# Other homes for four intermediates of the token mixer, four expert weight loads issued at other points, and a scatter moved in the last expert

**Trace summary.** One profiled execution on the slowest core, in us unless ns is written; L12 is line 12 of the kernel. 1 busy time (PEld: TensorE's weight loads), 2 busy tenths in 40 slices (PEclk: granted clock), 3 DMA queues, 4 the chain that ended last, 5 costly groups with the idle time before them and its releaser, 6 DMA issues.

```text
span 1152.3 us, 16178 instructions
## 1 busy us (share of the span) xinstructions
PE 1095.2 (95%) x6390; PEld 481.0 (42%) x6392; DVE 317.8 (28%) x742; ACT 197.2 (17%) x384; POOL 54.6 (5%) x104
## 2 busy tenths in 40 slices
PE   8999999999999999999999999999999999999997
PEld 7877776333333333333333333333333333333334
DVE  2364564322222222222221222222222222222223
ACT  3233322212111111111111101111111111111124
POOL 8004220000000000000000000000000000000000
PEclk9999999999999999999999999999999999999999
DMA  9712349999999999999999999999999999999971
GB/s 338 243 44 77 94 162 431 420 428 428 429 428 428 428 428 428 428 428 429 428 428 427 428 427 428 428 429 428 428 428 428 430 428 428 428 429 428 427 312 38
DMA packets 42929, 432.26 MB, mean 375 GB/s; under 512 B 5588, under 2 KB 9032, under 8 KB 17800
## 3 DMA queue, kind: packets, MB, share of 16 engines
q1 hardware_dynamic: 42184, 430.11, 89.3%
q10 hardware_dynamic: 704, 1.58, 0.4%
HBM read 430.62 MB, written 1.05 MB: 375 GB/s over the span
## 4 chain that ended last, share of the span: by engine, by line
PE 56%; DMA 41%; issue 1%; ACT 1%; DVE 1%; SPq 0%; DVEq 0%; ACTq 0%
PE ps L1305 52%; DMA ring<-in_w_dram 32%; DMA ka<-in_w_dram 5%; DMA bkv<-in_w_dram 3%; PE ps L1987 1%; PE ps L1893 1%; PE ps L1971 0%; DMA xb<-in_x_dram 0%; PE ps L1821 0%; PE ps L1441 0%; ACT bu L689 0%; SPq L320 0%; SPq L317 0%; PE ps L1594 0%; DVE t L1021 0%
## 5 line engine op out<-in xcount | busy, mean ns | idle before, releaser
L1305 PE MATMUL ps<-ring,ay 128*64 128x512 f32 x1024 | 241.9, 616 | 32.9 <-DMA ring<-in_w_dram 31.9
L1305 PE MATMUL ps<-ring,gqk 128*64 128x512 f32 x1024 | 224.4, 596 | 5.4 <-DMA ring<-in_w_dram 5.2
L1217 DVE COPY t<-ps 128x512 f32<-128x512 f32 x32 | 22.1, 692 | 494.5 <-PE ps L1305 494.5
L1305 PEld LDWEIGHTS ps<-ring,ay 128*64 128x64 f32 x1024 | 70.8, 140 | 179.4 <-issue 130.4
L1305 PEld LDWEIGHTS ps<-ring,gqk 128*64 128x64 f32 x1024 | 73.7, 138 | 152.9 <-issue 144.5
L1305 PE MATMUL ps<-ring,bu 128*128 128x256 f32 (+1 forms) x256 | 88.7, 494 | 0.3 <-DVE bu L1271 0.3
L795 ACT ACTIVATE t<-ps 128x512 f32<-128x512 f32 x32 | 19.1, 598 | 382.4 <-PE ps L1305 382.4
L1305 PE MATMUL ps<-bu,ring 128*128 128x256 f32 (+2 forms) x352 | 68.2, 360 | 1.2 <-DVE bu L873 1.2
L1305 PE MATMUL ps<-yb,ohgt 64*128 64x512 f32 x264 | 65.6, 615 | 0.8 <-ACT yb L810 0.8
L1305 PEld LDWEIGHTS ps<-bu,ring 128*128 128x128 f32 (+1 forms) x352 | 58.7, 186 | 10.4 <-DMA ring<-in_w_in_dram 1.4
L1305 PEld LDWEIGHTS ps<-ring,bu 128*128 128x128 f32 x256 | 46.7, 190 | 32.3 <-issue 28.8
(11 more groups left out here) (370 smaller groups left out, 780.6 us busy)
## 6 DMA issues: line engine op xcount, KB each, us to landing
ring<-in_w_dram SPq DMA_DIRECT2D x126, 2048.0 KB, 24.9
lg<-in_w_dram SPq DMA_DIRECT2D x16, 2048.0 KB, 25.8
bkv<-in_w_dram SPq DMA_DIRECT2D x16, 2048.0 KB, 30.3
ka<-in_w_dram SPq DMA_DIRECT2D x16, 2048.0 KB, 27.3
bu<-in_w_dram SPq DMA_DIRECT2D x16, 2048.0 KB, 28.7
ring<-in_w_in_dram SPq DMA_DIRECT2D x5, 2048.0 KB, 19.8
ring<-in_w_out_dram SPq DMA_DIRECT2D x8, 512.0 KB, 3.7
ring<-in_w_ple_gate_dram SPq DMA_DIRECT2D x4, 1024.0 KB, 26.8
```

The source lines that it names most:

```text
L1217: dve.tensor_copy(HS[:, 512:1024].rearrange("p (j q) -> p j q", j=4), bank(5).rearrange("p (q j) -> p j q", j=4)).then_inc(hs1, 1)
L1305: return pe.matmul(out_, lhs, rhs, start=start, stop=stop, skip_group_check=shared)
```

**Starting point.**

| | before |
|---|---|
| median of 3 runs | 1153.5 us (1153.19 to 1154.71) |
| the profiled execution | 1154.12 us, span 1152.3 us |
| PE / DVE / ACT busy | 95% / 28% / 17% of the span |
| granted TensorE clock, mean | 0.989 |
| HBM traffic | 430.62 MB read, 375 GB/s over the span |
| DMA, 260 to 1100 us | 428 GB/s |
| chain that ended last | PE 56%, DMA 41% |

**Computes.**

```python
def moe(u, w_router, b_router, w1, b1, w2, b2):        # w1 (32,1024,2048), w2 (32,1024,1024)
    logits = (xf @ w_router + b_router)
    top_v, top_i = lax.top_k(logits, TOP_K)
    gates = jax.nn.softmax(top_v, axis=-1)
...
    def expert_block(args):
        hgl = xb @ w1[e] + b1[e]
        x_glu = jnp.minimum(hgl[:, :D_FF], SWIGLU_LIMIT)
        x_lin = jnp.clip(hgl[:, D_FF:], -SWIGLU_LIMIT, SWIGLU_LIMIT)
        act = (x_lin + 1.0) * (x_glu * jax.nn.sigmoid(SWIGLU_ALPHA * x_glu))
        return (act @ w2[e] + b2[e]) * w_b[:, None]

def reference(x, ...):
    u = rmsnorm(h, norm_mix[i])
    proj = u @ w_in[i]
    h = h + jnp.concatenate([y_rw, y_gla], axis=-1) @ w_out[i]
    h = h + moe(rmsnorm(h, norm_ffn[i]), ...)
    h = h + jax.nn.sigmoid(rmsnorm(h, norm_ple[i]) @ w_ple_gate[i]) * (p[i] @ w_ple[i])
    return rmsnorm(h, norm_final)
```

**Change tried.** W and U0 of the RWKV group (WM, U0) move from slot 10 to XB, the read-out factors (REFF) and the transitions (GTS) from slot 11 to T34 and AY. SyncE's loads ahead of the loop get another order and other conditions: w2's second chunk of expert 0 (`load_w2(0, 1)`) stands behind gg_ps, the first (`load_w2(0, 0)`) is one load instead of four pieces that wait for each other, the chunks of expert 1 and 0 into LG, the ring and BKV stand ahead of the second load of x, which now waits for o_ps since XB is in use longer, and the chunk into BU is loaded in two halves. In the last expert's first product (`final`) TensorE does the second-last scatter before k = 2 and turns the one-hot matrix before k = 4; both stood in the last second stage.

```diff
-        WU = slot(10).rearrange("p (w t h d) -> p w t h d", w=2, t=TT, h=NH)
-        WM, U0 = (slot(10)[:, 1024 * i:1024 * (i + 1)].rearrange("p (t c) -> p t c", t=TT) for i in range(2))
-        REFF = slot(11)[:, 0:1024].rearrange("p (t h w) -> p t h w", t=TT, h=HP)
-        GTS = slot(11)[:, 1024:2048].rearrange("p (c h w) -> p c h w", c=2, h=HP)
+        WU = XB[:, :].rearrange("p (w t h d) -> p w t h d", w=2, t=TT, h=NH)
+        WM, U0 = (XB[:, 1024 * i:1024 * (i + 1)].rearrange("p (t c) -> p t c", t=TT) for i in range(2))
+        REFF = T34[:, 1024:2048].rearrange("p (t h w) -> p t h w", t=TT, h=HP)
+        GTS = AY[:, 0:1024].rearrange("p (c h w) -> p c h w", c=2, h=HP)
...
+            sp.wait_ge(gg_ps, 2)
+            load_w2(0, 1)
             sp.wait_ge(go_ps, 2)
-            for n in range(4):
-                if n:
-                    sp.wait_ge(landed_2[0], 16 * n)
-                cs = slice(1024 * n, 1024 * (n + 1))
-                sp.dma_start(W2B[0][:, cs], w2_v[0, 0, 0][:, cs]).then_inc(landed_2[0], 16)
-            sp.wait_ge(landed_2[0], 64)
-            sp.wait_ge(wu_ps, 2)
+            load_w2(0, 0)
+            sp.wait_ge(y_gla, 1)
+            load_w1(1, 1, 0)
+            sp.wait_ge(bv_ok, 1)
+            sp.wait_ge(reff_ps, 1)
+            sp.wait_ge(o_ps, 2)
+            load_w1(0, 0, 1)
+            load_w1(1, 1, 3)
             for t in range(TT):
                 sp.wait_ge(x_in, 16 * (t + 1))
                 sp.dma_start(XB3[:, t, :], x[0, P * t:P * (t + 1), :]).then_inc(x_in, 16)
-            sp.wait_ge(reff_ps, 1)
-            sp.wait_ge(y_gla, 1)
-            load_w1(1, 1, 0)
-            load_w1(0, 0, 1)
-            sp.wait_ge(bv_ok, 1)
-            load_w1(1, 1, 3)
-            sp.wait_ge(o_ps, 3)
-            load_w2(0, 1)
             sp.wait_ge(ovar, 3)
...
             load_w1(1, 1, 1)
+            sp.dma_start(W1B[1][2][:, 0:2048], w1_v[0, 1, 2][:, 0:2048]).then_inc(landed_o[2], 16)
             sp.wait_ge(wout_used, 1)
             load_w1(0, 0, 2)
             sp.wait_ge(lg_ps, 4)
-            load_w1(1, 1, 2)
+            sp.dma_start(W1B[1][2][:, 2048:4096], w1_v[0, 1, 2][:, 2048:4096]).then_inc(landed_o[2], 16)
...
                 for k in range(KC):
...
+                    if k == 2 and final:
+                        pe.wait_ge(ys_ok, i + 1)
+                        scatter(scattered)
+                    if k == 4 and final:
+                        turn_back(i, 6)
                     if k % 2 == 0:
-                        pe.wait_ge(on[k // 2], h * 16 + 16)
+                        pe.wait_ge(on[k // 2], h * 16 + (32 if odd and k == 4 else 16))
...
-                if last:
-                    turn_back(i, 6)
-                else:
+                if not last:
...
-                pe.wait_ge(ys_ok, i + 1)
-                scatter(scattered)
+                if not last:
+                    pe.wait_ge(ys_ok, i + 1)
+                    scatter(scattered)
```

More of the change, by code:

```diff
@@ L1942, in ple_product, with w1_stage @@
                 ins.then_inc(pw_ps, 1)
-            def w1_stage(i, h, odd, start=START, ple=None, middle=None):
+            def w1_stage(i, h, odd, start=START, ple=None, middle=None, final=False):
                 pe.wait_ge(xg_ok, i + 1)
@@ L2004, in w2_stage @@
                         pe.wait_ge(act_ok, i * 2 + (k // 4 + 1))
-                        pe.wait_ge(landed_2[k // 4], h * 32 + 16 * (odd + 1) + (0 if k else 48))
+                        pe.wait_ge(landed_2[k // 4], h * 32 + 16 * (odd + 1))
                     if k == 6 and halves:
@@ L2034, in pair @@
                             return
+                        final = last and i + 2 == NE * nb
                         if ends:
-                            w1_stage(i + 1, h + odd, 1 - odd, 0 if last else START, odd if ple else None)
+                            w1_stage(i + 1, h + odd, 1 - odd, 0 if last else START, odd if ple else None, final=final)
                         else:
-                            w1_stage(i + 1, h, odd)
+                            w1_stage(i + 1, h, odd, final=final)
             def experts(nb):
```

**Predicted.** The end was taken to be set by when the weight stream gets going, not by TensorE. 1153.5 - 2.8 (earlier loads) - 0.3 (end) = 1150.4 us, range 1147.4 to 1153.2 us.

**Effect.** The kernel needs nearly the same time, 0.3% more.

The changed kernel takes 1157.34 us (median of 20 runs, 1152.97 to 1160.92) against 1153.79 us for the kernel before in the same rounds (20 runs, 1152.77 to 1156.66). The ratio is 1.003, interval 1.002 to 1.004. The changed kernel spreads over 8 us, the one before over 4 us.

A forecast was written before the change was run, and what follows sets the result against it.

The forecast's parts named there:

- that depends on the router, not on loads: Ahead of the expert loop: the first refill, issued at 208.51 us, was taken to depend on the router and not on loads.
- The term for the earlier loads, 2.8 us,: Weight stream before the loop: w2's second chunk and the LG chunk use idle DMA time; capped gain of 2.8 us.
- The 1.2 us that I took off for the start of an empty queue: At the first refill: starting an empty DMA queue costs 1.2 us, taken off the 4.0 us of backlog.
- The backlog that I counted as lost stream time: DMA queues at the first refill, 208.51 us: 4.0 us of issued loads still stand, lasting until about 212.5 us.
- The term for the end, 0.3 us gained,: Last expert's second product: removing the 1.99 us scatter gains only some 0.3 us, since the product waits for VectorE's activation anyway.
- That the scatter itself falls into waits for chunks in its new place: Last expert's first product: the moved scatter, 1.99 us before, falls into waits for chunks there.
- The way to the other side that I named: Before the router: x's second half lands near 181 us; if after the output projection's sums, refills slide 4 us, giving 1154.5 us.

**Why the prediction was wrong.**

**The main cause.** I forecast 1150.4 us and faster; it was 1157.34 us against 1153.79 us. Expert 0's first w2 chunk, 2 MB, had been loaded in four pieces, each waiting for the one ahead, and the change made it one load. While that whole chunk was being moved, TensorE, in a stretch of several hundred 64x64 matmuls, stood still for 2.10 us between two equal matmuls at no semaphore. Behind the stop the granted clock was 0.50 (156 to 158 us), and the same work took 1.79 us more. With only the pieces put back the changed kernel took 1152.56 us, 4.8 us less than the whole change (the kernel before took 1153.79 and 1153.73 us beside them), and was 0.13% faster than the kernel before (0.02 to 0.23%). A chance fall of the clock doesn't explain these 4.8 us: the profiles of both had one around the router, and the fastest executions differ by 3.0 us too (1149.96 and 1152.97 us). The same pair without the scatter and the turn moved in the last expert says the same: 0.16% below the kernel before with the pieces, 0.35% above it with the whole chunk. With only the one load put into the kernel before the same stop came back, 1.92 us long, with a clock of 0.57 behind it (152 to 160 us). There its price in time isn't shown (0.12%, interval -0.04 to 0.29%): half the executions took 1157 to 1160.5 us, the others about 1152 us, and none of those was profiled, so whether they had the stop is not known.

**Where the stop turns into a loss.** The stop alone does not put the kernel above the one before. With the last expert's scatter and turn put back alone, the profiled execution stood still for 2.65 us, kept a clock of 1.00 around the router and took 1153.88 us, the time of the kernel before. Its first refill came 3.35 us late, but from there to the last w1 chunk's product it took 886.42 us instead of 889.95 us: the early loads and the backlog together made up for the stop. It was the fastest of five executions (median 1157.47 us), so this is one case and not the rule. The profiled execution of the whole change lost another 3.53 us to a lower clock around the router and 1.3 us in the last stage, and took 1160.67 us. Over its 20 executions the time goes with the clock: the nine of 1158.4 us and more had a mean granted clock of 0.982 to 0.985, the eleven below 0.985 to 0.989.

**Why instructions.** In each trace a transfer of instructions (q8, 0.02 MB) is recorded shortly ahead of the stop's end: at 151.52 us in the changed kernel and 150.38 us with the pieces back, and TensorE went on 2.43 and 2.31 us later. In the three other traces with a stop or a rest of one it is 2.25 to 2.31 us. Counted in TensorE's own progress the record is late with the whole chunk: TensorE has begun 3508 to 3521 matmuls and weight loads when it comes, against 3358 to 3395 in the five traces without it. And the records of this queue go with TensorE's progress and not with time: one that comes between 158.1 and 163.0 us comes at 3791 to 3807 begun instructions in all eight traces. The Trainium skill (Runtime: NRT & Kernel Launch, "Instruction fetch mechanics") says that each sequencer fetches its instructions through a DMA queue of its own in blocks of 16 KiB, and that the cost is "mostly hidden"; the block's size agrees with the trace (0.02 MB). If that is the mechanism, here a load of 2 MB was enough to bring 2.10 us into the open. The trace doesn't name the engine that a block is for, and no run changed the instruction load itself, so that the whole chunk causes the stop is shown by experiment, but that it does so by holding up TensorE's instructions rests on these five traces that agree and is not shown.

**The step that failed** is the one that took TensorE's way to the router as untouched: "that depends on the router, not on loads". The sum had terms for the weight stream and the last stage, and none for TensorE's way there. From 152 to 204 us TensorE is on the chain of work nearly without a break, and a delay there moves the first refill; in the profiled executions that refill went from 208.51 to 214.84 us.

**The term for the earlier loads, 2.8 us,** had the right sign. With early loads and moved tensors alone the time fell by 0.16% or 1.8 us (0.04 to 0.28%, 0.5 to 3.2 us). From the first refill to the last w1 chunk's product the kernel before took 889.95 us, and the two variants with early loads and four pieces 887.38 and 887.74 us, 2.6 and 2.2 us less. But their refills came 1.86 and 2.65 us late, and a late refill shortens this stretch by itself (to 887.87 us with extra matmuls in the kernel before), so it isn't shown that these 2.6 and 2.2 us are the loads' gain. The 1.2 us that I took off for the start of an empty queue were measured by no run. What I had overlooked is what the gain is made of. The backlog that I counted as lost stream time also covered a late TensorE: with 3.5 us of idle matmuls ahead of the first expert the kernel before rose by 0.12% (0.02 to 0.22%), and in its profile the refill came 4.44 us late and the last chunk's product only 2.36 us. With the loads moved ahead this reserve is gone: DMA moved 0 GB/s just before the refill (212 to 214 us in the changed kernel).

**The clock in the router stretch.** Around 200 to 210 us it fell to the lower of its two levels, 1.2 GHz, in five of the eight profiles, also in one whose code up to there was that of the kernel before, and not in one that had the 2.65 us stop. So it isn't shown that the change brings this fall. It is shown that it costs: 2.67 us up to the first product and 0.86 us in it in the profiled execution of the change, with no backlog to hide it. The Trainium skill (TensorE: Matmul & The Clock Gate, "What's actually happening") says that the activity monitor's window is free-running and does not start with the kernel, so that the point of a change of clock varies from run to run; this fits that one kernel takes 1149.28 to 1155.92 us. What decides it in this stretch stays open.

**The term for the end, 0.3 us gained,** had its sign wrong. The product did start 0.43 us sooner behind the last chunk, but the scatter had been TensorE's work while VectorE made the activation. Without it TensorE idled 1.46 us, and in two of the three profiles with that idle time the clock fell and the product took 8.78 us instead of 7.09 us; in the third it took 7.09 us. Alone in the kernel before this part cost 0.10% (0.01 to 0.19%). Taken out of the changed kernel it moved nothing that can be measured (ratio 1.0035 without it, in five executions, 1.003 with it). That the scatter itself falls into waits for chunks in its new place held: the last chunk's product started at 1098.41 us with this part alone and at 1098.46 us without it.

**The way to the other side that I named,** x arriving too late for the residual addition, did not happen. Its second half landed at 183.85 us, some 3 us later than forecast but ahead of its use. The output projection and the transposes behind it took as long as before: 14.18 us from 178.12 to 192.30 us in the changed kernel, 14.18 us from 175.32 to 189.50 us in the kernel before.

The parts, each by its own run, are -1.8 us for the early loads alone, +1.2 us (0.10%) for the end alone and some 4.8 us for the whole chunk in flight in the changed kernel, together 4.2 us against 3.55 us measured; the intervals of the parts are wide enough for the difference.

**What to carry to other kernels.**

A load that is split into pieces that wait for each other may be there for the sake of something that has no name in the source, here probably the instructions of an engine that runs hundreds of short ones: look for idle time put down to "issue" between equal instructions, and for the instruction record ahead of its end. Before taking work of a few microseconds out of an engine's wait, ask what clock the work behind it will then get. And a backlog in a queue is also a reserve: count what it covers before calling it waste.

**What was not expected of the hardware.**

- With one 2 MB load in flight, at 0.77 to 0.90 DMA share (145 to 152 us), TensorE stood still for 1.92 to 2.65 us at no semaphore in three kernels; with pieces of 0.5 MB that wait for each other, at a share of 0.51 to 0.54, it stood for 0.45 us in one kernel and came 0.3 us late in the other; at a share of 0.27 to 0.38 there was no stop.
- TensorE went on 2.25 to 2.43 us after the start of the instruction record in all five traces with a stop or a rest of one.
- With the same 1.46 us of idle time ahead, the last second product took 8.78 us twice and 7.09 us once.
- One execution with a stop of 2.65 us near 152 us took 1153.88 us, no more than the kernel before (1154.36 us).
